# Loads and stores moved across stage borders of an eight-core decoder step, and a sample tile run at half width

### What is the reference?

```python
def even_mix(x, shift_prev, s0, conv_prev, w_in, w_out, rw, conv_w):
    p = x @ w_in
    yA, shift_new, s_new = rwkv7_mix(pA, shift_prev, s0, *rw)     # state recurrence, 8 heads x 64
    yB, conv_new = short_conv_mix(pB, conv_prev, conv_w)
    return concat([yA * silu(zA), yB * silu(zB)]) @ w_out, ...
def odd_mix(x, kv_bufs, w_in, w_out):
    p = x @ w_in                       # q, k, v of three groups, and z
    for g, (window, dilation) in enumerate(((128, 1), (512, 4), (2048, 16))):
        # prompt: attention over a dilated window; sample: over a cache and the 8 new positions
        ...
        new_bufs.append(nbuf)          # the last `window` keys and values, an output
    alpha = softmax(stack(lses))       # merge of the three groups
    return (sum(alpha * outs) * silu(z)) @ w_out, new_bufs
# each layer: x <- LayerNorm(ALPHA * x + mixer(x))
```

### Which lines change?

- The odd projection's first weights (two chunks) and first two x tiles are loaded during the gated projection. Its first tile, the sample rows, uses unsplit weights and waits only for their load. One x tile is split ahead of the weights instead of four.
- The stores of new keys and values are issued in the odd projection, out of SBUF, beside each tile's store to scratch.
- The sample attention's inputs (39 transfers, with the last weights) are issued in window attention, seven after each block's own loads. The old-cache part now takes 26 transfers of 256 KB instead of 6 larger ones.
- The merge's inputs, the residual rows and the norm's parameters are issued at the start of sample attention. Merged rows stay in SBUF for the last projection.
- The sample tile of the time mix works on one of its two chunks with 2 levels instead of 5, and the final states are stored before its rows.

```diff
+        wc = early["w"] if early else ctx.enter_context(nc.sbuf_tensor(f"{ph}_w", [P, RAW, KD, CW], FP32))
...
-            for c in range(RAW):
+            for c in range(0 if early is None else RAW, RAW):
...
-                pe.wait_ge(s["w_split"], c + 1)
+                if lo is None:
+                    pe.wait_ge(s[f"w_loaded{b}"], 16 * sum(len(w) for w, _ in chunks[b:c + 1:SLOTS]))
+                else:
+                    pe.wait_ge(s["w_split"], c + 1)
...
-            for t in split_order[0:4]:
-                split(t)
             if x_source is not None:
                 for t in range(SLOTS):
                     split(t)
+            for t in split_order[0:1]:
+                split(t)
             split_w()
-            for t in split_order[4:]:
+            for t in split_order[1:]:
                 split(t)
             for n, (c, (lo, rows, *_)) in enumerate(work):
...
+        normed = lambda t: HP if t == NPT else UNITS
+        levels = lambda t: SAMPLE_LEVELS if t == NPT else L
+
+        def works(t, g):
+
+            return g == 0 or t < NPT
...
+            def store_state(t, dst, slot):
+                sp.wait_ge(s["s_new"], index[t, 0 if t == NPT else 1] + 2)
+                for here, there in sides(slot, dst):
+                    sp.dma_start(there, here).then_inc(s["state_out"], 16)
+
             for t in range(STEPS):
+                if t - 2 == NPT:
+                    store_state(NPT - 1, state_p_out, 0)
+                    store_state(NPT, state_s_out, 3)
...
+            sp.wait_ge(s["gated"], NT)
+            next_x(sp)
...
+                if t == 5:
+                    next_weights(pool)
...
-                    m = tr(bank[k // 4][:, (k % 4) * P:(k % 4) * P + n], yin[0:n, k * P:(k + 1) * P], ident[0:n, 0:n])
+                    m = tr(bank[k // 4][:, (k % 4) * P:(k % 4) * P + n], y[0:n, t, k * P:(k + 1) * P], ident[0:n, 0:n])
...
+            share = -(-len(beside) // NB)
             for b in range(NB):
                 load(b)
-
-                if b == NB // 2:
-                    beside(sp)
-            after(sp)
+                for part in beside[b * share:(b + 1) * share]:
+                    part(sp)
+            for part in beside[NB * share:]:
...
+def sample_loads(p1s, caches, old_mask, new_mask, own_in, into, sems):
+
+
+    def piece(sem, dst, src):
+        return lambda eng: eng.dma_start(dst, src).then_inc(sems[sem], 16)
+
+    parts = []
+    for name, c in (("qn", 0), ("kn", NG * AW)):
+        for g in range(NG):
+            parts.append(piece("small", into[name][:, g, :], p1s[:, :, c + g * AW:c + (g + 1) * AW].rearrange("b t n -> (b t) n")))
+    parts.append(piece("small", into["om"][:], old_mask))
+    parts.append(piece("small", into["own"][:], own_in))
+    parts.append(piece("small", into["nm"][:], new_mask.rearrange("o r n -> (o r) n")))
+    for which, name in ((0, "K"), (1, "V")):
+        at = 0
+        for cache, step, n in ((caches[1], 4, 4), (caches[2], 16, 8), (caches[0], 1, 1)):
+            rows = cache[0:1, :, which, :, :].rearrange("o (m r) h d -> m (o r) (h d)", r=step)
+            for r in range(n):
+                parts.append(piece(name, into[name][:, at:at + 1, :], rows[:, r:r + 1, :]))
+                at += 1
+    for g in range(NG):
+        c = (2 * NG + g) * AW
+
+        def new_values(eng, g=g, c=c):
+            eng.wait_ge(sems["vn_zero"], 1)
+            eng.dma_start(into["Vn"][0:NS, g, :], p1s[:, :, c:c + AW].rearrange("b t n -> (b t) n")).then_inc(sems["small"], 16)
+        parts.append(new_values)
+    return parts
+
+
+def sample_attention(nc, ident, into, y_out, kept, next_loads):
 
...
+            next_loads(sp)
...
-                v.tensor_copy(y[:, slot, :], bank[7][0:DT, :]).then_inc(s["out"], 1)
+                v.tensor_copy(y_out, bank[7][0:DT, :]).then_inc(s["out"], 1)
...
+        tiles = [(t * P, P, [(0, P, p1[t * P:(t + 1) * P, cols])] + kept_rows(t)) for t in range(first, last)]
         if near:
             lo = (X_TILES - 1) * P
-            tiles.append((lo, O_LEFT + NS, [(0, O_LEFT, p1[lo:lo + O_LEFT, cols]), (O_LEFT, NS, p1s[0][:, cols])]))
+            outs = [(0, O_LEFT, p1[lo:lo + O_LEFT, cols]), (O_LEFT, NS, p1s[0][:, cols])]
+            if kv is not None:
...
+                if kv is not None:
+                    outs.append((row, NS, o[f"kv{w}_sample"][w - DT:, kv, part]))
...
+                def load_odd_w(eng):
+                    for c in range(SLOTS):
+                        eng.dma_start(odd_w[:, c], odd_chunks[c][0][0].rearrange("(k p) n -> p k n", p=P)).then_inc(odd_in[f"w_loaded{c}"], 16)
+
+                def load_x1(eng):
+                    for i, t in enumerate(x_order[0:SLOTS]):
+                        eng.wait_ge(even_out[f"xT_stored{t % SLOTS}"], 16 * (t // SLOTS + 1))
+                        eng.dma_start(x1_in[:, i, :, 0:x_rows(t)], x1T[t, :, :, 0:x_rows(t)]).then_inc(odd_in[f"x_loaded{i}"], 16)
...
+        def load_merge(eng):
+
+            z_rows = p1[S_OWN:N_S, C_QKV:]
+            for t in range(T_OWN):
+                rows = slice(t * P, (t + 1) * P)
+                eng.dma_start(st[:, t, :, :], stats[rows]).then_inc(merge_in[f"loaded{t}"], 16)
+                eng.dma_start(z[:, t, :], z_rows[rows, :]).then_inc(merge_in[f"loaded{t}"], 16)
+            eng.dma_start(z[0:NS, T_OWN, :], p1s[0][:, C_QKV:]).then_inc(merge_in[f"loaded{T_OWN}"], 16)
+            for t in range(T_OWN):
+                eng.dma_start(x_last[:, t, :], x1[t * P:(t + 1) * P, :]).then_inc(odd_out["params"], 16)
+            eng.dma_start(x_last[0:NS, T_OWN, :], x1s).then_inc(odd_out["params"], 16)
+            for dst, src in ((g_last, a["ln_g"][1]), (b_last, a["ln_b"][1])):
+                eng.dma_start(dst[:], src.rearrange("(o n) -> o n", o=1).broadcast_to([P, D])).then_inc(odd_out["params"], 16)
+        sample_attention(nc, ident, into, merged[0:DT, T_OWN, :], sample_in, load_merge)
+        merge_windows(nc, st, z, merged, merge_in)
+        tiles = [{"n": P, "out": [(0, P, o["y"][lo:lo + P, :])]} for lo in range(0, N_OWN, P)]
+        tiles.append({"n": NS, "out": [(0, NS, o["y_sample"])]})
...
```

More of the change, by code:

```diff
@@ L97, in _, with project_in @@
                         sp.sem_clear(sem)
-def project_in(nc, ph, x_high, x_low, chunks, kept, x_source=None, ident=None, pad_rows=(), few=None, beside=(), mix=None, x_tiles=None):
+def project_in(nc, ph, x_high, x_low, chunks, kept, x_source=None, ident=None, pad_rows=(), few=None, beside=(), mix=None, x_tiles=None, early=None):
     NB, BESIDE = 6, 6
@@ L137, in project_in @@
         stage = ctx.enter_context(nc.sbuf_tensor(f"{ph}_stage", [P, NB, CW], FP32))
-        if x_source is not None or x_tiles is not None:
+        if early:
+            x_in = early["x"]
+        elif x_source is not None:
             x_in = ctx.enter_context(nc.sbuf_tensor(f"{ph}_x_in", [P, SLOTS, KD, P], FP32))
@@ L143, in project_in @@
         s = Sems(nc, ctx, ph, "one ident_zero ident w_high w0_high w0_low w_split tile_done even_out odd_out "
-                              "mu0 mu1 mix_in mix_out tap_in u_made tanh gate_mid gate_out x_high x_split x_loaded0 x_loaded1 " + " ".join(f"stored{i}" for i in range(NB)), kept)
+                              "mu0 mu1 mix_in mix_out tap_in u_made tanh gate_mid gate_out x_high x_split " + " ".join(f"stored{i}" for i in range(NB)), kept)
         block = ctx.enter_context(nc.Block())
-        first_x = [tile[0] // P for tile in chunks[0][1] if tile[0] is not None] if x_tiles is not None else []
-        split_order = first_x + [t for t in range(X_TILES) if t not in first_x] if x_tiles is not None else []
+        split_order = early["order"] if early else []
         def split_tile(t):
@@ L188, in _ @@
                         pool.wait_ge(s["tile_done"], ends[c - SLOTS])
+                    if early:
+                        pool.wait_ge(s["w_split"], c)
                     raw, high, low = wc[:, c % RAW, :, 0:cw], w_high[:, b, :, 0:cw], w_low[:, b, :, 0:cw]
@@ L663, in _ @@
                     next_rows(sp)
[L664 to L667, removed]
             for b in range(SLOTS):
@@ L720, in finish_a @@
             def finish_a(t):
+                n = normed(t)
                 pool.wait_ge(s["var"], t + 1)
-                g.tensor_tensor(rstd[:], var[:], half[:], ALU.pow).then_inc(s["rstd"], 1)
+                g.tensor_tensor(rstd[:, 0:n], var[:, 0:n], half[:, 0:n], ALU.pow).then_inc(s["rstd"], 1)
             def finish(t):
-                b = t % SLOTS
+                b, n = t % SLOTS, normed(t)
+                chunks_ = n // HP
+                yb, out = y[:, b, 0:HD * n], yout[:, b, 0:HD * n]
+                chunked = lambda ap: ap.rearrange("p (c n) -> p c n", c=chunks_)
+                of_units = lambda ap: ap.rearrange("p c (q d) -> p c q d", q=HP)
                 pool.wait_ge(s["ynorm"], t + 1)
                 pool.wait_ge(s["bonus"], t + 1)
```

(105 more changed lines are left out.)

211 lines of the change are left out of this document (79 added, 132 removed).

### Where does the old version spend its time?

One profiled execution on the slowest core, in us unless ns is written; L12 is line 12 of the kernel. 1 busy time (PEld: TensorE's weight loads), 2 busy tenths in 40 slices (PEclk: granted clock), 3 DMA queues, 4 the chain that ended last, 5 costly groups with the idle time before them and its releaser, 6 DMA issues. The chain is left out here.

```text
span 2167.0 us, 50601 instructions; the slowest of 8 cores (2139.5 to 2167.0 us)
## 1 busy us (share of the span) xinstructions
PE 1785.2 (82%) x22237; PEld 1572.6 (73%) x22237; DVE 903.6 (42%) x1845; ACT 405.5 (19%) x903; POOL 682.8 (32%) x385
## 2 busy tenths in 40 slices
PE   3899999999999669998989999299469999674344
PEld 3899999999999648877778788188357777563221
DVE  3422235334212156777777776555350000142133
ACT  1100000000111023433334333111120000042110
POOL 3022222101322042444434443554136466000101
PEclk9899999999999869999999999599789999896577
DMA  7744444333211272234343300355342333447512
GB/s 174 185 149 134 146 126 120 88 96 96 85 54 43 60 145 35 41 76 132 61 118 55 72 18 9 94 204 172 126 158 79 122 115 120 122 91 198 153 46 75
DMA packets 143637, 227.27 MB, mean 105 GB/s; under 512 B 24776, under 2 KB 92806, under 8 KB 143050
## 3 DMA queue, kind: packets, MB, share of 16 engines
q1 hardware_dynamic: 121590, 147.59, 24.0%
q0 software_dynamic: 17568, 56.01, 10.3%
q10 hardware_dynamic: 4260, 20.43, 3.1%
HBM read 156.82 MB, written 85.58 MB: 112 GB/s over the span
## 5 line engine op out<-in xcount | busy, mean ns | idle before, releaser
L228 PE MATMUL ei_ps<-ei_w_high,x_high 128*128 128x336 f32 (+4 forms) x1616 | 495.1, 306 | 39.6 <-DVEq L296 30.3
L228 PE MATMUL ei_ps<-ei_w_high,x_low 128*128 128x336 f32 (+4 forms) x1616 | 495.4, 307 | 0.0
L228 PE MATMUL ei_ps<-ei_w_low,x_high 128*128 128x336 f32 (+4 forms) x1616 | 494.9, 306 | 0.0
L228 PEld LDWEIGHTS ei_ps<-ei_w_high,x_high 128*128 128x128 f32 (+2 forms) x1616 | 297.8, 184 | 42.6 <-DVEq L296 30.3
L228 PEld LDWEIGHTS ei_ps<-ei_w_low,x_high 128*128 128x128 f32 (+2 forms) x1616 | 298.1, 184 | 1.8
L228 PEld LDWEIGHTS ei_ps<-ei_w_high,x_low 128*128 128x128 f32 (+2 forms) x1616 | 297.2, 184 | 1.8
L190 POOL TENSOR_TENSOR ei_w_high<-ei_w,ei_one 128x2688 fp32r<-128x2688 f32 (+1 forms) x13 | 54.2, 4169 | 504.3 <-PE ei_ps L228 495.2
L228 PE MATMUL oi_ps<-oi_w_high,x_high 128*128 128x512 f32 (+1 forms) x352 | 140.6, 399 | 6.0 <-POOL oi_w_low L193 6.0
L228 PE MATMUL oi_ps<-oi_w_high,x_low 128*128 128x512 f32 (+1 forms) x352 | 140.1, 398 | 0.0
L228 PE MATMUL oi_ps<-oi_w_low,x_high 128*128 128x512 f32 (+1 forms) x352 | 139.7, 397 | 0.0
L311 DVE TENSOR_TENSOR ei_stage<-ei_ps,ei_mu 128x336 f32<-128x336 f32 (+5 forms) x85 | 42.7, 502 | 178.7 <-PE ei_ps L228 144.2
(11 more groups left out here) (273 smaller groups left out, 3249.1 us busy)
## 6 DMA issues: line engine op xcount, KB each, us to landing
oi_w<-in_odd_w_in POOLq DMA_DIRECT2D x10, 2048.0 KB, 10.0
em_rkv<-s_p SPq DMA_DIRECT2D x32, 384.0 KB, 5.5
em_rkv<-s_p_before POOLq DMA_DIRECT2D x32, 384.0 KB, 6.5
s_p<-oi_stage SPq DMA_DIRECT2D x42, 256.0 KB, 2.0
s_p<-ei_stage SPq DMA_DIRECT2D x60, 168.0 KB
s_p_before<-ei_stage SPq DMA_DIRECT2D x60, 168.0 KB
ei_x_in<-in_xT SPq DMA_DIRECT2D x15, 512.0 KB, 6.4
out_kv_sample<-in_cache ACTq DMA_DIRECT2D x15, 512.0 KB
```

Source lines behind the costliest of these rows:

```text
L228: mm = nc.tensor.matmul(ps[n % NB][0:rows, 0:cw], x[:, k, lo:lo + rows], y[:, b, k, 0:cw], start=(k == 0 and i == 0), stop=(k == KD - 1 an ...
```

### How long did it take before?

| what | value |
|---|---|
| median of 3 runs | 2166.48 us |
| the profiled execution's own time | 2168.76 us |
| its span, slowest core (core 1) | 2167.0 us |
| spans of the eight cores | 2139.5 to 2167.0 us |
| PE busy | 1785.2 us (82%) |
| DVE / ACT / POOL busy | 903.6 / 405.5 / 682.8 us |
| DMA | 227.27 MB, mean 105 GB/s |

### Did it help?

Faster: a run takes 4.5% less time than it did.

The changed kernel takes 2073.41 us (median of 4 runs) against 2170.48 us before: a ratio of 0.9553, 95% interval 0.9494 to 0.9612. The forecast was 2085 us with a range of 2060 to 2112. In some executions the cores of one die are granted a lower clock and the time is some per cent longer, one of the four on either side here (2227.22 and 2158.71 us): the medians count them, the ratios leave them out (without them 2166.48 and 2071.35 us), and where such an execution was profiled, cores 0 to 3 are read, which it left alone.

A forecast was written before the change was run, and what follows sets the result against it. From the time mix's tail on, TensorE's idle stretches at stage borders were taken as the path. Gains of 25 + 5 + 27 + 9 + 9 + 8 = 83 us from 2166.5 gave 2083, called 2085 us, range 2060 to 2112.

The forecast's parts named there:

- main statement: From the time mix's tail to the end, TensorE's idle stretches at stage borders, while first loads land, are the path.
- the step that failed: Window attention's fifth block waited 34.2 us for keys behind fourteen cache stores; 26 cache pieces take their place, 5 us gained.
- The way feared for the other side: 26 cache pieces between prompt blocks' loads hold up every heavy block, giving back some 50 us: 2135 us; within 2%, chance 0.06.
- The border to the odd projection: Between gated and odd projection, early weights and x leave one x split and the weight split, about 15 us: 25 us gained.
- Sample attention: Its waits of 14.3 and 12.7 us, another load wait and the last store's landing go by loading before: 27 us.
- The merge and the last projection: The merge's 9.1 us input wait goes, merged rows no longer travel out and back (6 us), last projection saves 3.
- The last term: In the last projection, parameters and later rows being there already save 3 us.
- The time mix's sample tile: Half its units and two levels: a third of the serial part and some of the tile's own chain give 8 us.

### Why the prediction came true, and where its terms missed

The forecast was 2085 us, and 2073.4 us were measured (2170.5 before): the direction and the size held, 83 us forecast against 97 (98.2 on the mean of the cores). Its main statement was that from the time mix on the idle borders between stages are the path. That held: TensorE's busy time fell by 12 us, and the rest of the gain is time in which it stood idle. But that the sum is near is in part luck. Against the stages as measured, window attention was forecast 26 us too low and the time mix 9; the odd projection with its border was 10 us too high, sample attention 7, the merge and the last projection 5.

**The main cause of the measured gain** is that the stores of new keys and values left window attention. With these fourteen stores alone put back between the fourth and fifth block's loads, the kernel took 2112.2 us, and window attention went from 94.2 to 134.4 us. The prediction said that this stage would gain 5 us, since 26 pieces of 256 KB of the sample's cache would take the stores' place in the queue. It gained 31.3 us. This is the step that failed: stores and pieces were counted as like for like. They differ little in bytes (5728 KB of stores, 6656 KB of pieces) but in two other things. The stores went from DRAM to DRAM, and the DMA engines were nearly full at 107 to 240 GB/s while they ran, where the pieces and block loads from DRAM to SBUF run at up to 400; and all of them stood ahead of one block's loads, where at most seven pieces follow each block's. With only the two largest put back, 4096 KB in two of fourteen issues, the stage still lost 27.4 of the 40.2 us, so the number of issues is not it. With all fourteen behind the stage's loads, the stage lost 3.0 us and the border behind it 10.1: 27 of the 40 us hang on the place. Whether the low rate or the one lump weighs more was not tested. The trace of the kernel before showed all this: the DMA view lists the sizes, and in SyncE's timeline, where each store takes 0.55 to 0.71 us, the four loads of 64 KB behind them take 17.42.

The Trainium skill, page "DMA: Bandwidth & Descriptors", section "Queues, rings and completion order", says that each DMA engine consumes the descriptors of one issuer's row in ring order. The trace is in keeping with it: with the fourteen stores put back, issuing a single 256 KB piece behind them held SyncE for 17.18 us, and the fifth block's first load went out 38.9 us after the fourth block's last, against 4.0 us without them. The queue is not all of it: with the stores behind the stage's loads, GpSimd's stores of 66 KB in another queue landed after 10.7 us on core 1 instead of 1.9.

**The way feared for the other side**, that the cache pieces between the prompt's loads would hold up the heavy blocks by 50 us, did not come: of the 17.4 us that TensorE now waits for keys, 15.2 are at the stage's start. With the stores and the pieces both there the stage was 9 us longer than before, which may be the pieces' share and was not tested.

**The border to the odd projection** was forecast to gain 25 us with 15 us left, as the first weights and x tiles are loaded during the gated projection. It gained 32.0 with 6.7 left, but the projection then took 16.9 us more (281.6 to 298.5), so 15.1 net. The step missed was what an earlier start runs into: 12.6 us of it is TensorE standing with all six PSUM tiles full, since VectorE and ScalarE copy nothing out before all eleven x tiles are split. On core 1 the last split ended 29.3 us after TensorE's first matmul of the stage before the change and 50.4 us after it now. With copies placed between the splits the projection took 283.7 us (cores 0 to 3) and the kernel 2058.6 to 2060.3 us. Another 3.8 us is the wait for the split of the first weights, which now stands inside the projection.

**Sample attention** was forecast at 27 us and gained 20.2: 12.9 in the stage and 7.3 at its border. The three waits for loads did go (14.3, 5.6 and 12.7 us on core 1), and one of 2.7 us for GpSimd came; what was not counted is that half of the first was the border itself. The same instruction, TensorE's first of the stage, still waits 7.14 us after the change, now for the barrier alone (last number of the row, from core 1's timeline after). This is read from the two traces and was not tested.

```profile
1946.80 1.42 PE L2178 MATMUL sa_b<-ident,sa_qn 8*128 8x8 f32 x12 [7.14 <-PEq L92]
```

**The merge and the last projection** were forecast at 18 us (9.1 for the inputs, 6 for the rows' way out and back, 3 for the parameters) and gained 12.7. The wait for the merged rows and what stands before it went from 37.0 us (first line below, core 1 before) to 24.9 (second line, core 1 after). The last term, 3 us, measured 0.6: in the trace before, TensorE waits for no parameter there.

```profile
PE oo_b L1555 <- DMA oo_yin<-s_y: 37.0, 1, 37.0
...
PE oo_b L1587 <- PEq L92: 24.9, 1, 24.9
```

**The time mix's sample tile** was forecast at 8 us; stage and border gained 17.0. With the tile at full width again 10.7 us went back and the kernel took 2081.1 us. The border's other 3 us fit the final states' stores, 4.95 us of issuing, which no longer stand behind the last rows at the border; the forecast had not counted them, and no run moved them alone. Another 3.3 us of the stage are not explained.

### What carries over to other kernels?

A transfer in a queue is costed by its bytes at the rate that they reach there and by what stands behind it, not by counting issues: before putting something in another's place, read sizes and rate from the DMA view of that stretch. A store whose data lies in SBUF should go from there when it is made, since here it cost nothing that can be seen (298.5 us of the odd projection with these stores, 299.2 without), and the copy from DRAM to DRAM afterwards stood ahead of loads that the next block waited for. And where a stage is made to start earlier, ask what paces its first tiles: here the gain of the border was half given back until the engines' own order of work followed the earlier start.

### What did the runs show of the hardware?

- A VectorE subtraction of 128x1024 with both inputs in SBUF takes 1.23 us alone and up to 10.08 us beside a GpSimd operation of 9.93 us. The Trainium skill, page "SBUF — State Buffer", section "SBUF: two separate sides", says that the pair of ports which VectorE and GpSimd share is locked for a whole instruction, a VectorE operation with two SBUF inputs against a GpSimd one that reads SBUF included, and that the other waits. The trace agrees: four subtractions took 20.32 us, beside GpSimd's 8.01 and 9.93 us.
- With a stage's first loads issued ahead of it, the border still costs TensorE 6.7 us (odd projection) and 7.3 us (sample attention), against 38.7 and 14.6 before.
- SyncE's issue of one transfer mostly took 0.3 to 0.8 us, and 10.95 us (16 KB), 13.02 and 17.18 us (256 KB) behind stores of 4 to 6 MB. Such a row in the timeline tells of what was issued before it, not of the transfer that it names.
- Those stores also held up another queue: GpSimd's stores of 66 KB landed after 7.7 to 12.2 us beside them and after 1.9 to 2.0 us without.
- With the DMA engines full on core 1, the rate was 173 GB/s from 1940 to 1960 us before the change, while the copies from DRAM to DRAM ran, and 404 GB/s from 1880 to 1885 us after it, in loads from DRAM to SBUF: the busy share does not tell how much is moved.
